# Tiles on 128-byte multiples, and expert weights loaded in another order around the routing

**Profiler page.** How to read it: one execution, slowest core, us unless ns; L and a number is a source line. 1 busy time by engine, 2 the same in 40 slices (tenths; PEclk the granted TensorE clock), 3 DMA queues, 4 the chain that set the end, 5 groups by cost and what they waited for, 6 DMA issues and landing times.

```text
span 1470.1 us, 23082 instructions
## 1 busy us (share of the span) xinstructions
PE 1450.8 (99%) x8767; PEld 946.3 (64%) x8767; DVE 607.0 (41%) x937; ACT 427.1 (29%) x614; POOL 276.2 (19%) x214
## 2 busy tenths in 40 slices
PE   9999999999999999999998999999999999999998
PEld 9999998445444544454598999974454455445445
DVE  5967547222322232223468674462223223222324
ACT  4385552111211121112144764421121112111211
POOL 5753441000000000000076544310000000000000
PEclk9999999999999999999999999999999999999999
DMA  9666765899999999999585658568999999999993
GB/s 298 214 209 194 252 221 222 352 422 421 421 422 422 422 422 422 422 421 421 216 273 166 227 174 289 191 254 350 421 422 421 422 422 422 422 422 422 421 421 135
DMA packets 131640, 496.62 MB, mean 338 GB/s; under 512 B 6129, under 2 KB 74986, under 8 KB 81898
## 3 DMA queue, kind: packets, MB, share of 16 engines
q1 hardware_dynamic: 131544, 495.60, 85.6%
q10 hardware_dynamic: 18, 0.01, 0.0%
HBM read 494.53 MB, written 1.05 MB: 337 GB/s over the span
## 4 chain that ended last, share of the span: by engine, by line
PE 87%; issue 6%; DVE 2%; DMA 2%; POOL 1%; ACT 0%; SPq 0%; DVEq 0%; POOLq 0%; ACTq 0%
PE bank L756 29%; PE bank L766 14%; PE bank L790 8%; PE bank L738 8%; PE bank L483 7%; PE bank L485 7%; PE bank L484 7%; PE bank L695 2%; DMA raw<-in_w_in_dram 2%; PE bank L722 1%; PE bank L776 1%; PE bank L781 1%; POOL wlo L335 1%; DVE conv L1283 1%; PE bank L590 0%
## 5 line engine op out<-in xcount | busy, mean ns | idle before, releaser
L756 PE MATMUL bank<-weights,xg 128*64 128x512 f32 x2048 | 445.0, 592 | 0.0
L756 PEld LDWEIGHTS bank<-weights,xg 128*64 128x64 f32 x2048 | 146.9, 137 | 291.4 <-issue 291.2
L766 PE MATMUL bank<-weights,m_ht 128*64 128x512 f32 x1024 | 227.2, 595 | 0.7 <-ACT m_ht L1015 0.7
L483 PE MATMUL bank<-xs_hi,wlo 128*128 128x256 f32 x768 | 217.8, 284 | 7.5 <-POOL wlo L335 3.9
L484 PE MATMUL bank<-xs_lo,whi 128*128 128x256 f32 x768 | 214.0, 279 | 0.0
L485 PE MATMUL bank<-xs_hi,whi 128*128 128x256 f32 x768 | 213.9, 279 | 0.0
L335 POOL TENSOR_TENSOR wlo<-raw,whi 128x1024 fp32r<-128x1024 f32 x70 | 174.9, 2500 | 183.4 <-ACT whi L856 180.4
L856 ACT ACTIVATE whi<-raw 128x1024 fp32r<-128x1024 f32 x144 | 150.2, 1059 | 155.1 <-PE bank L485 100.8
L1153 POOL TENSOR_TENSOR pick_w<-pick,weight 128x224 f32<-128x224 f32 x64 | 34.6, 562 | 851.4 <-PE bank L781 834.5
L1565 DVE TENSOR_TENSOR m_t<-bank,m_sg 128x256 f32<-128x256 f32 x64 | 27.2, 425 | 356.4 <-ACT m_sg L1011 356.4
L1560 DVE SCALAR_TENSOR_TENSOR y_lo<-bank,slot_gate,y_hi 128x512 fp32r<-128x512 f32 x128 | 96.0, 750 | 166.9 <-ACT y_hi L1019 166.9
(11 more groups left out here) (250 smaller groups left out, 1750.4 us busy)
## 6 DMA issues: line engine op xcount, KB each, us to landing
weights<-in_exp_w_dram SPq DMA_DIRECT2D x192, 2048.0 KB, 18.3
raw<-in_w_in_dram SPq DMA_DIRECT2D x104, 512.0 KB, 4.7
raw<-in_w_branch_dram SPq DMA_DIRECT2D x24, 512.0 KB, 4.5
raw<-in_w_out_dram SPq DMA_DIRECT2D x16, 512.0 KB, 3.8
shw<-in_sh_w_dram SPq DMA_DIRECT2D x6, 1024.0 KB, 4.9
lnp<-in_ln_g_dram SPq DMA_DIRECT2D x4, 512.0 KB, 7.1
lnp<-in_ln_b_dram SPq DMA_DIRECT2D x4, 512.0 KB, 8.6
tab<-in_tables_dram SPq DMA_DIRECT2D x2, 766.0 KB, 7.6
```

The costliest lines, as they stand in the source:

```text
L483: nc.tensor.matmul(o, a_lo, b_hi, start=start, stop=False, skip_group_check=True)
L756: mm = nc.tensor.matmul(bank[UP_BANK[X]][64 * e:64 * e + 64, :], xg[:, k, 2 * X + e], slots[n % SLOTS][:, :, e, k * FE:(k + 1) * FE], star ...
L766: mm = nc.tensor.matmul(bank[Y_BANK[i]][64 * e:64 * e + 64, :], m_ht[:, X, j, 64 * e:64 * e + 64], slots[n % SLOTS][:, X, e, j * D + half ...
```

**Starting point.**

| what | us |
|---|---|
| median of 3 runs | 1470.92 |
| lowest, highest | 1470.82, 1472.28 |
| the profiled execution, its own time | 1471.88 |
| its span in the profile | 1470.1 |
| TensorE (PE) busy | 1450.8 (99%) |
| TensorE weight loads (PEld) busy | 946.3 (64%) |
| VectorE (DVE) busy | 607.0 (41%) |
| ScalarE (ACT) busy | 427.1 (29%) |
| GpSimd (POOL) busy | 276.2 (19%) |

**Reference program.**

```python
for l in range(DEPTH):                                  # DEPTH = 2
    m = token_mixer(x, ...)                             # w_in, w_branch, w_out
    x = layer_norm(ALPHA * x + m, ln1_g[l], ln1_b[l])
    f = moe_ffn(x.reshape(B * S, D), ...)
    x = layer_norm(ALPHA * x + f, ln2_g[l], ln2_b[l])

# moe_ffn, for each token t
scores = sigmoid(x2 @ router_w)                         # group-limited top 8 of 64
gate_w = sel / sel.sum(-1, keepdims=True) * ROUTED_SCALE
routed = sum over the chosen e of gate_w[t, e] * ((silu(x2 @ w1[e]) * (x2 @ w3[e])) @ w2[e])
shared = (silu(x2 @ s_w1) * (x2 @ s_w3)) @ s_w2
return shared + routed
```

**Patch.** Every kept tile starts on a multiple of 128 bytes, where it was 32. The shared up weights move from slot 3's first half to slot 1's second half and are loaded earlier, at the point where slot 1's second half got its expert weights. Slot 3's first half is loaded where the shared weights were, its second half when both tiles have had their layer norm. Slot 1's second half is loaded when the shared up projection has ended.

```diff
-        place = [(nc.sbuf_base + 31) // 32 * 32]
+        place = [(nc.sbuf_base + 127) // 128 * 128]
...
         def keep(name, shape, dt=F32):
             t = at(name, shape, dt, place[0])
-            place[0] += (int(np.prod(shape)) * 4 + 31) // 32 * 32
+            place[0] += (int(np.prod(shape)) * 4 + 127) // 128 * 128
             return t
...
         raw = at("raw", [RING, PB, CW], F32, slot_at[3])
-        shw = at("shw", [2, KD, FE], F32, slot_at[3])
+        shw = at("shw", [2, KD, FE], F32, slot_at[1] + 4 * UNIT)
...
                 wait_alone(sp, br_ready, l, 6)
                 for v in range(4):
                     gl_pieces(2, 0, v)
-                    if v % 2 == 0:
-                        up_load(1, v // 2, 2)
+                    if v == 0:
+                        up_load(1, 0, 2)
+                    elif v == 2:
+                        for j, w in enumerate((sh_w1, sh_w3)):
+                            sp.dma_start(shw[:, j], w[l].rearrange("(q k) f -> q k f", k=KD)).then_inc(sh_in.sem, 16)
...
                 sp.wait_ge(lo_odd.sem, lo_odd(l, N_PIECES // 2))
-                for j, w in enumerate((sh_w1, sh_w3)):
-                    sp.dma_start(shw[:, j], w[l].rearrange("(q k) f -> q k f", k=KD)).then_inc(sh_in.sem, 16)
+                up_load(3, 0, QUAD)
                 sp.wait_ge(used.sem, used(l, N_PIECES))
                 sp.dma_start(shw2[:], sh_w2[l].rearrange("(j q) d -> q j d", q=P)).then_inc(sh2_in.sem, 16)
                 down_load(2, 0)
                 sp.wait_ge(ln.sem, ln(l, 12))
+                up_load(3, 1, QUAD)
                 sp.wait_ge(sh_ps.sem, sh_ps(l, 2))
-                up_load(3, 0, QUAD)
-                up_load(3, 1, QUAD)
+                up_load(1, 1, 2)
```

**Effect.** Slower: a run takes 0.54% more time than it did.

The changed kernel took 1478.94 us (median of 4 runs, 1478.01 to 1481.38) beside 1470.93 us of the kernel before: the ratio is 1.0054, with a 95% interval of 1.0042 to 1.0066. It is slower by 8.0 us; 1470.5 us had been forecast, with 1473.5 as the upper end. The profiled execution took 1478.01 us, its span is 1476.2 us. The change adds two lines to the file, so L485 to L487 of after are L483 to L485 of before, L740 is L738, L758 is L756 and L697 is L695.

A forecast was written before the change was run, and what follows sets the result against it. TensorE was taken to set the time where the loads act. 0 us from the loads and 0 to -3 us from the layers' starts gave 1470.5 us, range 1466.5 to 1473.5 (faster 0.20, same 0.68, slower 0.12).

The forecast's parts named there:

- The early loads of slot 3: Around the routing: 2 MB moved from 253.51 to 221.52 us, 2 MB some 19 us earlier; wanted only at 289.26 us, gain 0 us.
- The late half of slot 1: First up projection: 2 MB issued at 253.51 us, there at 260 to 261 us, wanted at 263.8 us; 0 us lost.
- The way to a slower kernel that had been named as the strongest: Slot 1's late half lands after 263.8 us, say 3 us late in each layer, giving 1476.5 us; slower had chance 0.12.
- The quads (four experts each) have nothing to gain from the alignment: Expert stage: the steady quad, 29.08 us, runs at TensorE's pace, so alignment gains nothing.
- the transfers at each layer's start: 512 KB pieces, 7.20 + 10.93 us in the first layer: speed assumed unchanged; a tenth faster gives some 3 us over both layers.

**Why the prediction was wrong.**

**The main cause of the outcome** is where the aligned tiles lie to one another. The 128-byte multiples alone, with the loads in their old order, make the kernel slower by 0.62% (1479.95 us beside 1471.13 us); the new load order alone leaves it where it was (1471.83 us). The alignment moved whi and wlo (the high and low parts of the mixer's weights, which TensorE loads) 832 bytes further on, while xs (the split input, which it streams past them) stayed. Their distance within 256 bytes went from 64 to 128, and the 2,304 matmuls that stream xs now start 118.9 ns apart instead of 114.1 ns. With xs moved by 64 bytes in the changed kernel, and every weight slot still on its 128-byte multiple, the kernel took 1471.67 us: the loss was gone. With the slots moved by 192 bytes instead, which gives the distance of 64 again, it took 1471.04 us. That this distance sets the time is shown; why TensorE is slower at one than at another is open.

The sum fits roughly, as an estimate from the two traces: 4.8 ns times 2,304 is 11.1 us. 11.1 less 5.3 is 5.8 us, and the spans differ by 6.1 us. The timed medians differ by 8.0 us, and this isn't split up: the 34 other timed executions of the kernel before have a clock of 0.995 to 1.000, and the pace of their matmuls was not traced. The windows of the kernel before show such a stretch, the first line, and of the kernel after none at the same place, the second:

```profile
20.00:50.00 30.00, 27.87 (x233) 27.67 (x232) 18.62 (x22) 12.62 (x13) 24.41 (x28) 0.95 0.93 313
```

```profile
20.00:50.00 30.00, 30.00 (x255) 30.00 (x254) 22.01 (x22) 12.61 (x13) 24.47 (x29) 1.00 0.88 315
```

TensorE waits there less, but not less in the whole: its waits for other engines add up to 13.3 us before and 13.0 us after, and behind waits of 2.1 and 2.2 us its clock stayed full in the kernel after. Why the clock fell in one of the two executions and not in the other was not tested.

Point by point:

- *The early loads of slot 3 fill idle transfer time and gain 0 us, since TensorE sets the time.* Right. The transfers ran at 431 GB/s in 245 to 250 us where they had stood still, a quad went from 29.08 to 29.05 us, and the new load order alone gave a ratio of 1.0004.
- *The late half of slot 1 lands about 3 us ahead of its use and costs 0 us.* Right in both parts. The load was issued at 257.43 us and landed 7.4 us later, at 264.8 us; the second half of the first up projection, which needs it, starts at 260.96 + 6.94 = 267.9 us, so 3.1 us were to spare. In the second layer it was issued at 990.18 us and landed 7.8 us later, 2.7 us ahead of its use. The two halves of the first up projection take 13.88 us together before and after. The way to a slower kernel that had been named as the strongest, this half landing too late, did not happen.
- *The quads (four experts each) have nothing to gain from the alignment.* Right: with the slots on 128-byte multiples the transfers of the first expert stage ran at 427 GB/s instead of 422, and a quad still took 29.05 us beside 29.08.
- *Of the alignment only the transfers at each layer's start matter, and that only as a gain of 0 to 3 us.* This is the step that failed. It took the alignment for a matter of transfers. For the mixer's matmuls it had no term at all, although the three groups of them hold 7% of the whole chain each, some 310 us: with 2,304 of them, 5 ns each are 11 us, more than anything else that the change could move. In place of 0 to 3 us gained, the alignment alone cost 8.8 us (1479.95 us beside 1471.13 us), by the pace of these matmuls. The range, cut to what transfers could do, then left no room for it. The gain at the start did not come either. The transfers' pieces took about as long as before (4.7 us from issue to landing before, 4.5 us after). Of the two that stood on the chain of the first layer (7.20 and 10.93 us) one was left after the change (7.06 us); work of VectorE took the other's place, and the first matmul behind it starts at 57.79 us instead of 57.95 us.

The trace of the kernel before did hold a hint. The same three instructions ran there at two even paces, 113.3 and 117.8 ns, and those with br_hi and br_lo as the streamed operand, which lie a multiple of 256 bytes from whi, at 119.2 ns, with a full clock and no wait in all cases. Matmuls of one shape with different paces are a sign that something in their operands' places or order counts.

The Trainium skill, "TensorE: Matmul & The Clock Gate", section "Step-by-step: what each phase is for", says that TensorE has two independent SBUF read ports, one for the streamed operand and one for the weights, and that loading the next weights does not take read bandwidth from the running matmul. Taken by itself, that gives no reason for the distance of the two operands to matter. In these runs it does: with the same instructions, 114.1 ns at a distance of 64 bytes and 118.9 ns at 128. The measurement decides, though it doesn't show where in the chip the two meet.

**What to carry to other kernels.**

A change of alignment moves every tile behind it, so it is also a change of the distance between operands: before it goes in, ask which pairs TensorE reads together, and how many matmuls do. Where one matmul with its own weight load follows another on the chain, measure the distance from start to start in both traces first; a shift like the 4% here (114.1 to 118.9 ns), at a full clock and without a wait, is a reason to suspect the operands' places, and some free bytes ahead of one of the two tiles are a cheap test. Try more than one size: 64 bytes ahead of xs brought the time back, 64 bytes ahead of the slots did not (1477.39 us), and 192 bytes there did. Give the two parts of a mixed change a run each: here one kernel with the new order alone (1471.83 us) and one with the new alignment alone (1479.95 us) settled at once which of them cost the 8 us.

**What the runs showed of the hardware.**

- The pace of these matmuls (256 streamed columns and a weight load of 128 columns each) depends on the distance of the two operands, the start of the loaded one less that of the streamed one, within 256 bytes: 64 gave 113.3 ns in most stretches (50 to 84 of the 96 groups; ratios 0.9999 to 1.0005), 192 gave an even 117.8 ns nearly throughout (1.0036 twice), 128 an uneven 118.8 to 118.9 ns in the mean (1.0054 and 1.0062). Each of the distances 64 and 192 was reached by moving either operand, with the same result, and the matmuls with the roles swapped follow the same rule. Zero was seen only with other tiles (br_hi and br_lo streamed), at 119.2 to 120.1 ns in all eight kernels. Why, and whether it holds for other shapes or types, is open.
- At a distance of 64 there are two paces, 113.3 and 117.8 ns, and TensorE keeps one of them over many matmuls. In the kernel before, the first pieces of layer 2 ran at 117.8 ns although the same code with the same addresses had run at 113.3 ns in layer 1. What picks the pace, and what makes it change, is open.
- The Trainium skill, "TensorE: Matmul & The Clock Gate", section "Wait — 56ns, not 53.3ns?", gives N / 2.4 GHz + about 2.5 ns from start to start of back-to-back warm matmuls, which would be an estimate of 109.2 ns for 256 columns. The best pace here, with a weight load for each matmul, was 113.3 ns.
- Transfers of 8 KB rows into the slots ran at 427 to 428 GB/s over 300 to 680 us where the slots start on a multiple of 128 bytes, and at 422 GB/s where they start 64 bytes past one; the two windows below are of the kernel after and of the changed kernel with its slots 192 bytes further. All eight kernels agree. TensorE was busy for all of the 380 us in both, so it brought nothing here.

```profile
300.00:680.00 380.00, 380.00 (x1988) 186.48 (x1986) 106.83 (x184) 67.98 (x118) 14.01 (x26) 1.00 1.01 427
```

```profile
300.00:680.00 380.00, 380.00 (x1988) 186.28 (x1986) 105.74 (x182) 67.62 (x117) 14.01 (x26) 1.00 1.01 422
```
